# A decoder layer's projection: two token blocks side by side, gates in two places, and the rotary addition on VectorE

### What does this kernel compute?

```python
hdn = rmsnorm(x, norm_gain)
q_a, k_a, v_a, g_a, q_b, k_b, v_b, g_b = split(hdn @ w_in)      # 3328 columns
q_a, k_a = rope(rmsnorm(q_a)), rope(rmsnorm(k_a))               # per head of 64
o_a = banded_attention(q_a, k_a, v_a, 127, sinks) * silu(g_a)
q_b, k_b = rope(rmsnorm(q_b)), rope(rmsnorm(k_b))
o_b = dilated_attention(q_b, k_b, v_b) * silu(g_b)              # patterns (128,1) (512,4) (2048,16)
out = x + concat(o_a, o_b) @ w_out
```

### Which lines change?

The groups of blocks 0 and 1 are interleaved, in an order that follows a new order of the weight blocks. Block 1's x is transposed by TensorE in four "turn" groups, which take a PSUM buffer like any other group, and is copied out by VectorE and ScalarE in turn. In blocks 2 to 7 gates 0 to 3 stand after the seventh chunk and gates 4 to 7 at the end. The addition `tc = ta + tb` leaves GpSimd for VectorE, which makes it behind the next group's cosine product; the normalising, the inverse norm and the stores follow a list of what each group has beside it. There are three buffers for the transposed x (two before), four for V of mixer B (two) and two for V of mixer A (one), and the x tiles and tables are loaded in other places.

```diff
-WCOLS = [512, 0, 1792, 256, 1280, 2048, 1536, 2304, 2560, 768, 1024, 2816, 3072]
+WCOLS = [512, 0, 1792, 256, 768, 1280, 1024, 2304, 2560, 2048, 2816, 1536, 3072]
 def wblock(col):
 V_AFTER = {2: 0, 5: 1, 8: 2, 12: 3}
-GROUPS = []
-for _n in range(NTB):
-    for _i in range(NQK):
-        GROUPS.append((_n, "qk", _i))
-        if _n and _i in V_AFTER:
-            GROUPS.append((_n, "vb", V_AFTER[_i]))
-    if _n == 0:
-        GROUPS += [(_n, "vb", _j) for _j in range(4)]
-    GROUPS.append((_n, "va", 0))
-    GROUPS += [(_n, "gate", _i) for _i in range(8)]
-NG = len(GROUPS) // NTB
+def make_groups():
+    groups = []
+    add = lambda n, kind, *which: groups.extend((n, kind, i) for i in which)
+    add(0, "qk", 0, 1, 2)
+    for j in range(4):
+        add(0, "qk", 3 + j)
+        if j == 3:
+            add(0, "gate", 0, 1)
+        add(1, "turn", j)
+    add(1, "qk", 0, 1, 2)
+    add(1, "gate", 0, 1)
+    add(1, "qk", 3, 4)
+    add(0, "qk", 7)
+    add(1, "qk", 5, 6)
+    add(0, "qk", 8)
+    add(1, "qk", 7, 8)
+    for n in range(2):
+        add(n, "gate", 2, 3)
+    for i in range(2):
+        add(i, "va", 0)
+        add(0, "vb", 2 * i)
+        add(0, "qk", 9 + i)
+        add(0, "vb", 2 * i + 1)
+        add(1, "qk", 9 + i)
+    for n in range(2):
+        add(n, "gate", 4, 5)
+    for i in range(2):
+        add(1, "vb", 2 * i)
+        add(0, "qk", 11 + i)
+        add(1, "vb", 2 * i + 1)
+        add(1, "qk", 11 + i)
+    for n in range(2):
+        add(n, "gate", 6, 7)
+    for n in range(2, NTB):
+        for i in range(NQK):
+            add(n, "qk", i)
+            if i in V_AFTER:
+                add(n, "vb", V_AFTER[i])
+            if i == 6:
+                add(n, "gate", 0, 1, 2, 3)
+        add(n, "va", 0)
+        add(n, "gate", 4, 5, 6, 7)
+    return groups
+GROUPS = make_groups()
+NG = len(GROUPS)
+of_kind = lambda kind: [(_n, _i) for _n, _kind, _i in GROUPS if _kind == kind]
+CHUNKS, VTILES, GATES = of_kind("qk"), of_kind("vb"), of_kind("gate")
+CHAIN, VTILE, GATED = ({_x: _k for _k, _x in enumerate(_list)} for _list in (CHUNKS, VTILES, GATES))
+TURNED = {_i: _g for _g, (_n, _kind, _i) in enumerate(GROUPS) if _kind == "turn"}
...
+FIRST_CHUNK = [0, 0] + [_n * NQK for _n in range(2, NTB)]
+LAST_GATES = [(0, 6)] + [(_n, 4) for _n in range(2, NTB)]
+LAST_CHUNKS = [2 * NQK - 1] + [(_n + 1) * NQK - 1 for _n in range(2, NTB)]
+def chunks_beside(lag, all_gates):
+    beside, left = [], []
+    for n, kind, i in GROUPS:
+        now = []
+        if kind == "qk":
+            left.append(CHAIN[n, i])
+            now = left[:-lag]
+        elif kind == "gate" and (all_gates or (n, i) in LAST_GATES):
+            now = left
+        left = left[len(now):]
+        beside.append(now)
+    return beside
...
-NXT, NCH, NSO, NSG, NPJ, NKP = 4, 5, 6, 4, 4, 2
+NXT, NXB, NCH, NSO, NSG, NVS, NPJ, NKP = 4, 3, 5, 6, 4, 4, 4, 2
...
+        def turn_x(g, j):
+            wait_pj_free(e, g)
+            e.wait_ge(s_xs16, 4 + j + 1)
+            for c in range(8):
+                i = e.transpose(out=tr_ps[g % NPJ][:, c, :], in_=xs16[j][:, c * 128:(c + 1) * 128], identity=ident_sb[:])
             i.then_inc(s_pj, 1)
...
+        def keep_second(g, j):
+            e.wait_ge(s_pj, g + 1)
+            e.activation(out=xsT[1][:, :, j * 128:(j + 1) * 128], in_=tr_ps[g % NPJ][:], func=AF.Copy).then_inc(s_x1s, 1)
...
+        beside = chunks_beside(2, True)
         for g, (n, kind, i) in enumerate(GROUPS):
+            if kind == "qk" and i == 0 and 1 < n < NTB - 1:
+                rms(4 * (n + 1), 4 * (n + 2))
+            for k in beside[g]:
+                inverse_norm(k)
             if kind == "qk":
-                if i == (12 if n == 0 else 0) and n + 1 < NTB:
-                    rms(4 * (n + 1), 4 * (n + 2))
-                if i >= 2:
-                    inverse_norm(n, i - 2)
                 square_and_copy(n, g, i)
-                if n == 0 and 8 <= i < 12:
-                    squares(i - 4)
+                p = position(n, i)
+                if n < 2 and p in (2, 3, 4, 6):
+                    x = 4 + (2, 3, 4, 6).index(p)
+                    squares(x)
+                    rms(x, x + 1)
+                if n < 2 and 16 <= p < 20:
+                    squares(8 + p - 16)
+                if n < 2 and p == 20:
+                    rms(8, 12)
+            elif kind == "turn" and i % 2:
+                keep_second(g, i)
             elif kind == "gate":
-                if i == 0:
-                    inverse_norm(n, NQK - 2)
-                    inverse_norm(n, NQK - 1)
-                gate(n, g, i)
-                if i >= 1:
-                    store_gate(n, i - 1)
-                if i == 7:
-                    store_gate(n, 7)
-                if n + 2 < NTB and i >= 4:
+                x = GATED[n, i]
+                gate(g, x)
+                if x:
+                    store_gate(x - 1)
+                if n < 2 and i >= 6:
+                    squares(12 + 2 * n + i - 6)
+                elif 1 < n < NTB - 2 and i >= 4:
                     squares(4 * (n + 2) + i - 4)
+        store_gate(len(GATES) - 1)
...
+        def add(k):
+            e.wait_ge(s_ta, k + 1)
+            e.wait_ge(s_tb, k + 1)
+            if k >= NCH:
+                e.wait_ge(s_o16, k - NCH + 1)
+            e.tensor_tensor(out=tc[k % NCH][:], in0=ta[k % NCH][:], in1=tb[k % NCH][:], op=ALU.add).then_inc(s_tc, 1)
...
+        added, beside = chunks_beside(1, True), chunks_beside(3, True)
         for g, (n, kind, i) in enumerate(GROUPS):
-            after_chunk = g and GROUPS[g - 1][1] == "qk"
             if kind == "vb":
                 copy_vb(n, g, i)
-                if n == 0:
-                    scale_x(4 + i)
-            if after_chunk:
-                rotate_sin(n, GROUPS[g - 1][2])
+            elif kind == "va":
+                copy_va(n, g)
+            elif kind == "turn" and i % 2 == 0:
+                keep_second(g, i)
+            if g and GROUPS[g - 1][1] == "qk":
+                rotate_sin(CHAIN[GROUPS[g - 1][0], GROUPS[g - 1][2]])
             if kind == "qk":
                 rotate_cos(n, g, i)
-                if i >= 3:
-                    normalise(n, i - 3)
-                if 0 < n < NTB - 1 and i in (1, 3, 5, 7):
+            for k in added[g]:
+                add(k)
+            for k in beside[g]:
+                normalise(k)
+            if kind == "qk":
+                p = position(n, i)
+                if n < 2 and 3 <= p < 7:
+                    scale_x(4 + p - 3)
+                elif n < 2 and 20 <= p < 24:
+                    scale_x(8 + p - 20)
+                elif 1 < n < NTB - 1 and i in (1, 3, 5, 7):
                     scale_x(4 * (n + 1) + i // 2)
-            elif kind == "va":
-                copy_va(n, g)
-            elif kind == "gate" and i == 0:
-                for x in range(NQK - 3, NQK):
-                    normalise(n, x)
     def gpsimd(e):
         w_view = T["w_in"].rearrange("(c p) e -> p c e", p=128)
-        def add(k):
-            cs = k % NCH
-            e.wait_ge(s_ta, k + 1)
-            e.wait_ge(s_tb, k + 1)
-            if k >= NCH:
-                e.wait_ge(s_o16, k - NCH + 1)
-            e.tensor_tensor(out=tc[cs][:], in0=ta[cs][:], in1=tb[cs][:], op=ALU.add).then_inc(s_tc, 1)
         def to_token_order(k):
             x = ks_upto(k) - 1
                           in_=o16[k % NSO][:].rearrange("p (r a j) -> p r a j", a=NA, r=NR)).then_inc(s_kp, 1)
         for b, c in enumerate(WCOLS):
-            if b == 1:
-                e.wait_ge(d_xt[1], 64)
...
-            add(k)
-            i = k % NQK
-            for x in range(k - 4, k + 1) if i == NQK - 1 else (k - 4,):
-                if i >= 4 and not is_q(x):
+            p = position(*CHUNKS[k])
+            for x in range(k - 4, k + 1) if k in LAST_CHUNKS else (k - 4,):
+                if p >= 4 and not is_q(x):
                     to_token_order(x)
...
+        e.wait_ge(d_xt[1], 64)
         load_tables(0)
-        for n, kind, i in GROUPS:
+        for k in range(4, 8):
+            e.wait_ge(d_w[k - 3], 16)
+            load_x(k)
+        load_tables(1)
+        beside = chunks_beside(5, False)
+        for g, (n, kind, i) in enumerate(GROUPS):
+            if kind == "qk" and i == 0 and 1 < n < NTB - 1:
+                load_tables(n + 1)
+            for k in beside[g]:
+                store_qk(k)
             if kind == "qk":
-                if i == (6 if n == 0 else 0) and n + 1 < NTB:
-                    load_tables(n + 1)
-                if i >= 5:
-                    store_qk(n, i - 5)
-                if n == 0 and 3 <= i < 7:
-                    e.wait_ge(d_w[2 + i - 3], 16)
-                    load_x(4 + i - 3)
-                if 0 < n < NTB - 1 and i in (3, 5, 7, 9):
+                p = position(n, i)
+                if n < 2 and 12 <= p < 16:
+                    load_x(8 + p - 12)
+                if n < 2 and 21 <= p < 25:
```

(155 more changed lines are left out.)

### What did one profiled run look like?

One profiled execution on the slowest core, in us unless ns is written; L12 is line 12 of the kernel. 1 busy time (PEld: TensorE's weight loads), 2 busy tenths in 40 slices (PEclk: granted clock), 3 DMA queues, 4 the chain that ended last, 5 costly groups with the idle time before them and its releaser, 6 DMA issues.

```text
span 971.7 us, 23497 instructions; the slowest of 8 cores (956.5 to 971.7 us)
## 1 busy us (share of the span) xinstructions
PE 792.5 (82%) x7456; PEld 426.1 (44%) x7456; DVE 647.4 (67%) x782; ACT 628.0 (65%) x950; POOL 355.8 (37%) x266
## 2 busy tenths in 40 slices
PE   1966898998989999999986677776667776797997
PEld 1422334443434434334444455554455555543443
DVE  2663394885948779395855589897668997832333
ACT  3761676667666776775869988889998987700000
POOL 3542154472734737255644632223440111100000
PEclk9977999999989999999999888888899998998999
DMA  9999556373644727327248896541865567089898
GB/s 179 159 196 161 142 120 156 77 163 93 141 115 98 180 60 162 105 62 161 79 143 222 148 226 167 150 120 47 207 213 143 120 159 199 3 246 309 283 291 257
DMA packets 175175, 152.03 MB, mean 156 GB/s; under 512 B 108112, under 2 KB 152144, under 8 KB 174544
## 3 DMA queue, kind: packets, MB, share of 16 engines
q1 hardware_dynamic: 142816, 110.64, 47.8%
q0 software_dynamic: 16208, 13.11, 8.5%
q10 hardware_dynamic: 16032, 26.78, 8.3%
HBM read 103.81 MB, written 48.23 MB: 156 GB/s over the span
## 4 chain that ended last, share of the span: by engine, by line
PE 44%; ACT 16%; issue 15%; DMA 12%; DVE 8%; POOL 1%; ACTq 1%; SPq 1%; DVEq 1%; POOLq 0%
PE pj_ps L252 17%; ACT Pb L852 9%; PE ol_ps L779 5%; PE st_ps L1097 5%; PE ol_ps L1097 5%; DMA w<-w_in 4%; DMA GTs<-g 4%; PE pj_ps L272 3%; PE st_ps L718 3%; PE rot_ps L264 2%; DMA mt<-MTs 2%; DVE tb L419 2%; ACT Rt L861 2%; PE ms_ps L260 2%; DVE acc L895 1%
## 5 line engine op out<-in xcount | busy, mean ns | idle before, releaser
L252 PE MATMUL pj_ps<-xsT,w 128*128 128x512 bf16 x1344 | 313.0, 388 | 13.4 <-DVE vst L434 8.8
L852 ACT ACTIVATE Pb<-st_ps 128x1024 bf16<-128x1024 f32 (+1 forms) x236 | 225.3, 1010 | 34.8 <-PE st_ps L718 34.0
L481 POOL TENSOR_TENSOR tc<-ta,tb 128x512 f32<-128x512 f32 x104 | 136.4, 1315 | 215.3 <-DVE tb L419 215.3
L779 PE MATMUL ol_ps<-Pb,V 128*64 128x128 bf16 (+1 forms) x1616 | 148.1, 246 | 74.0 <-DVE M L914 27.8
L252 PEld LDWEIGHTS pj_ps<-xsT,w 128*128 128x128 bf16 x1344 | 131.1, 99 | 176.5 <-issue 32.3
L411 DVE SCALAR_TENSOR_TENSOR ta<-pj_ps,gv,cosb 128x512 f32<-128x512 f32 x104 | 77.0, 740 | 115.9 <-ACT qc L329 113.9
L779 PE MATMUL ol_ps<-Pb,ones_sb 128*64 128x128 bf16 (+1 forms) x1616 | 144.7, 241 | 0.7 <-issue 0.7
L779 PEld LDWEIGHTS ol_ps<-Pb,V 128*64 128x64 bf16 x1616 | 94.5, 116 | 110.9 <-issue 105.3
L884 DVE TENSOR_TENSOR Pb<-Pb,mask_b 128x1024 bf16<-128x1024 bf16 (+1 forms) x172 | 119.0, 720 | 31.4 <-ACT Pb L852 30.8
L426 DVE TENSOR_TENSOR o<-tc,rinv 128x512 bf16<-128x512 f32 x104 | 132.1, 1282 | 8.1 <-DMA QTs<-o 8.1
L718 PE MATMUL st_ps<-Qc,Kc 64*128 64x128 bf16 (+1 forms) x1616 | 104.6, 244 | 22.1 <-ACT Pb L852 19.7
(11 more groups left out here) (51 smaller groups left out, 887.7 us busy)
## 6 DMA issues: line engine op xcount, KB each, us to landing
x<-x SPq DMA_DIRECT2D x128, 128.0 KB, 5.7
out<-acc ACTq DMA_DIRECT2D x128, 128.0 KB, 5.4
xt<-x SPq DMA_DIRECT2D x120, 128.0 KB, 3.7
QTs<-o SPq DMA_DIRECT2D x64, 128.0 KB, 3.9
GTs<-g ACTq DMA_DIRECT2D x64, 128.0 KB, 4.0
Qc<-QTs SPq DMA_DIRECT2D x16, 512.0 KB, 7.3
Gc<-GTs SPq DMA_DIRECT2D x16, 512.0 KB, 5.8
w<-w_in POOLq DMA_DIRECT2D x13, 512.0 KB, 28.7
```

Source lines behind the costliest of these rows:

```text
L252: i = e.matmul(pj(g)[:], lhsT=w16[:, dc, col:col + 128], rhs=xsT[n % 2][:, dc, :], start=(dc == 0), stop=(dc == 7))
L481: e.tensor_tensor(out=tc[cs][:], in0=ta[cs][:], in1=tb[cs][:], op=ALU.add).then_inc(s_tc, 1)
L779: i = e.matmul(at(ol[p, t, :]), lhsT=ones_sb[:] if t else v[h], rhs=pb[:, h, col:col + width], start=begin, stop=J.last and col + width == ...
L852: e.activation(out=Pb[k % NP][:, :, J.col0:], in_=st_ps[k % 2][:, :, J.col0:], func=AF.Exp).then_inc(s_exp, 1)
```

### What were the times without the change?

| | |
|---|---|
| median of 3 runs | 982.78 us (973.04 to 1003.85) |
| the profiled execution | 973.38 us; span of its slowest core 971.7 us |
| busy share of the span: TensorE, VectorE, ScalarE, GpSimd | 82%, 67%, 65%, 37% |
| L426 VectorE `o<-tc,rinv` | 104 x 1282 ns |
| L411 VectorE `ta`, L419 VectorE `tb` | 104 x 740 ns, 104 x 679 ns |
| L481 GpSimd `tc<-ta,tb` | 104 x 1315 ns |
| L488 GpSimd `kp<-o` | 40 x 2815 ns |
| load of a weight block `w<-w_in` | 13 x 512 KB, 28.7 us to landing |

### Did it help?

New time over old: 0.992, so faster.

The changed kernel takes 970.42 us, median of 17 runs (964.50 to 1028.65), against 980.65 (971.33 to 1018.97) for the kernel before. The ratio is 0.992, 95% interval 0.990 to 0.994: faster by 0.8%, about 8 us, where 938 us and 4% were forecast. (The medians hold executions in which a die ran at a lower clock; the ratios, which the text goes by, leave those out.) The profiled execution took 971.43 us, its slowest core 969.9 us.

What follows compares the result with a forecast made beforehand. The projection was held back by TensorE idling while weights arrive and by VectorE's work per chunk; from about 978 us, gains of 20 (head) and 24 (later blocks) gave 934, with a little lost to clock or stores 938, 80% range 920 to 958.

Steps and rivals of the forecast that it cites:

- The head: Blocks 0 and 1, run side by side, were to end at 142 us in place of 162, a gain of 20.
- ScalarE must now wait early for the next x tiles: In the head: x tiles come behind the weights; 10 us charged on 132 at best, giving 142.
- the 10 us: The charge in the head for ScalarE's early wait for x tiles that come behind the weights.
- While the weights arrive, TensorE has only block 0 to work on: In the head before the change: TensorE often stands still, busy 1.59 of 10 us from 80 to 90 us.
- Later blocks: Blocks after the head: half the gates moved into the middle, 53 us per block from 57.1, a gain of 24 us.
- The normalising falls to 0.7, so that a chunk is four operations of 0.7 us, 2.8, as before: VectorE in later blocks: the addition adds about 0.7 us per chunk and the normalising falls to 0.7, so 2.8 us stays.
- The strongest way to be slower: Key copies make addition and normalising both cost 1.4 us: VectorE about 65 us a block, about 1,005 us; slower by over 2%: 0.03.

### Why was the prediction wrong?

The sum had two gains, one in the head (blocks 0 and 1, side by side) and one in the later blocks, and the first of them had the wrong sign.

**The head was forecast to gain 20 us and lost about 9.** The step that failed is "ScalarE must now wait early for the next x tiles, which come behind the weights; I charge 10 us and expect 142, a gain of 20": it charged the head for tiles alone and nothing for a round trip between engines. The two blocks ended at 170.6 us (162 before). Each of the four transposes of block 1's x stands right behind a chunk of block 0 on TensorE, and VectorE scales the tile for that transpose only after it has had that same chunk from TensorE by way of ScalarE. Transposes started at 46.65, 56.13, 66.11 and 76.19 us, after waits for VectorE of 8.54, 4.67, 4.79 and 0.87 us, together 18.9. Behind these pauses the granted clock was low as well (0.53 and 0.67 of full speed from 40 to 60 us): a product of eight matmuls took 3.15 and 3.53 us where it takes 1.89 at full clock. This round trip between three in-order engines is the main cause of the small result. With VectorE's scaling put ahead of the chunk's cosine product, and nothing else changed, the last transpose came at 61.54 us and the kernel took 0.978 of the kernel before (0.972 to 0.985) instead of 0.992; with the four transposes put together behind the chunks it took 951.5 us, 0.978 (0.975 to 0.981), about 14 us less than the changed kernel.

The tiles, which the 10 us stood for, had a smaller part. The first transpose did wait for one: ScalarE squared a tile that landed at 39.1 us before it copied the chunk. With the tiles loaded 15 us or more earlier that wait fell from 8.54 to 5.55 us and the other three stayed, but the weights came later, the last transpose stayed at 76.42 us, and the kernel took 1.000 of the kernel before (0.996 to 1.003). Nor is the round trip the whole miss: with the transposes put together the two blocks ended at 151.2 us, not at 142. In that run the chain goes through a weight block and an x tile; the 9 us that are left were not followed further. The forecast added work per engine without following one tile through the engines.

**"While the weights arrive, TensorE has only block 0 to work on" was half wrong.** The gap that it was read from, 80 to 90 us, was ended by a store of V that still held one of two buffers: in the kernel before TensorE waited 8.4 us there, and 4.7 us in all for weights between 25 and 130 us. So more V buffers, or a quicker store, might have closed part of that gap without a second block; no run tries it.

**Later blocks were forecast to gain 24 us, from 57.1 to 53, and gained about 15 to 18.** The mechanism, gates in the middle of a block that let VectorE catch up, held for about half of it: a block took 54.2 us on the profiled core, and 53.7 against 56.3 as a mean of the cores. The two places for the gates are the part that was shown: with all gates at the end the kernel took 976.73 us, 1.001 of the kernel before (0.999 to 1.003), about 9 us more than the changed kernel, a block took 54.9 us as a mean of the cores, and TensorE again waited for the sine product, 15 times and 6.2 us in a 280 us stretch. The rest, 1.4 us per block, is not explained: with the gates and the addition both put back a block still took 54.7 us, 1.6 less than before, and the cause of that stays open.

**"The normalising falls to 0.7, so that a chunk is four operations of 0.7 us, 2.8, as before" was nearly right**: the normalising fell from 1282 to 726 ns and the addition costs VectorE 812, 0.26 us more per chunk than the normalising alone before. For the whole kernel the addition's move is neutral: with the addition back on GpSimd it took 0.994 (0.991 to 0.996), the same within the intervals as 0.992 (0.990 to 0.994). But the addition also lengthened each round between two transposes in the head, from 9.1 to 9.8 us as a mean of the cores.

**The strongest way to be slower, key copies that hold up both operations in every chunk, did not come.** GpSimd's 40 copies take 105 us in all, and on the profiled core 81 of the 104 additions met none.

The sum with the measured terms, as means of the cores: TensorE reaches the V tile of mixer A in block 2 at 216.0 us, where it reached it at 202.2; four gates that now stand ahead of that tile are 6.9 of this, so 7 us are lost up to there. The five blocks from there on gain 2.5 each, 13. That leaves 6; the attention starts at 494.7 us where it started at 500.5, and the whole kernel gained 8.

### What carries over to other kernels?

Before work is interleaved, follow one item through all engines in their program order: if an engine needs a result right behind the instruction that starts its production, every such place is a serial round trip (here 9.5 to 10 us from one to the next), however low the busy shares are. Then look at which wait ends a gap last before giving the gap to the largest transfer in flight, since a buffer may have been the cause. When one engine lags in a stretch and another has work that the first doesn't touch, put that work inside the stretch and not behind it.

### What did the runs show of the hardware?

An addition that meets a key copy on GpSimd is stopped rather than slowed. The timeline of both engines in the kernel after, in block 2:

```profile
197.22 0.68 DVE L527 TENSOR_TENSOR tc<-ta,tb 128x512 f32<-128x512 f32 x1
...
198.69 2.40 POOL L596 COPY kp<-o 128x512 bf16<-128x512 bf16 x1 [7.43 <-DVE o L533]
...
199.28 1.73 DVE L527 TENSOR_TENSOR tc<-ta,tb 128x512 f32<-128x512 f32 x1 [0.17 <-DVE tb L520]
```

The copy ends at 198.69 + 2.40 = 201.09 us and the addition at 199.28 + 1.73 = 201.01, while one that meets no copy takes 0.68 us. All 23 additions of this core that met a copy, which lasted 0.80 to 1.74 us, ended within 0.1 us of the copy's end. The Trainium skill, "SBUF — State Buffer", section "Who interferes with whom", says that a VectorE instruction with two inputs in SBUF contends with a GpSimd instruction that reads SBUF, and that the one that comes later waits until the other has finished; the rows agree.

Loads of x that were issued 15 us or more earlier, while the weight blocks were on their way, delayed the weights: TensorE waited 7.77 us for the second block on the profiled core, against 3.05, and as a mean of the cores that block landed at 32.9 us instead of 25.9. The kernel with the early loads was 0.8% slower than the one that held them back behind the weights, although the holding back had looked like the delay.
